# An attention and pooling block on eight cores: the head of the kernel takes keys, values and two query tiles from its own tokens first, and the halo tokens last

## The chip, the cores and the metric

The kernel runs on the 8 cores of one Trainium2 chip, each with its own share of the tokens. A time is microseconds (us) on the device, for the slowest core. The times shown are a median of three runs, and one more execution was profiled.

## The reference, cut to what matters

One encoder layer over 4096 tokens of width 1024: RMSNorm of `x`, one input projection into `[q | k | v | z_attn | u_pool | z_pool | g_attn | g_pool]`, windowed attention (128 tokens to either side, 8 query heads on 2 key/value heads), a pooling branch, two branch projections under gates, an output projection with residual, and a final RMSNorm.

```python
h = rms_norm(x, norm_g[l])
proj = jnp.einsum('bsd,de->bse', h, w_in[l])
q, k, v, z_a, u_b, z_b, g_a, g_b = jnp.split(proj, offsets, axis=-1)
attn = windowed_gqa(q, k, v, attn_sink[l]) * jax.nn.silu(z_a)
...
x = x + jnp.einsum('bsd,de->bse', merged, w_out[l])
return rms_norm(x, final_norm_g)
```

A query needs keys and values of its neighbours within 128 tokens, so a core with 512 tokens of its own needs keys and values for 128 more on either side: the 256 halo tokens.

## The kernel before

Each core holds 512 own tokens and 256 halo tokens (`OWN`, `halo`), with the model width on the partitions in 8 chunks of 128 (`KD`). Products are made in three passes of split numbers: a value is cut into a high and a low part, and `passes` issues high times high, high times low and low times high. ScalarE (ACT) makes the high part by a copy, VectorE (DVE) the low part by a subtraction. The input projection is cut into tiles of 128 output columns (`TILES`: k, v, q0 to q3, za0 to za3, and so on), each with a weight tile of 128x1024.

SyncE (SP) issues the loads, in an order written out by hand, from the first weight pieces and input chunks on. Every engine works through its own list in order, and semaphores tie the lists together.

The head. For input chunk k (`load_input`, 128x768), ACT makes `h_hi` (`input_hi`), DVE `h_lo` (`input_lo`), and TensorE (PE) adds the chunk's part of k and v, for own tokens (512 columns) and halo tokens (256 columns) side by side (`own_and_halo`). Beside it, from chunk 3 on, goes one chunk of q0 (`first_queries`). These three weight tiles come in pieces (`EARLY_PIECES`, `split_early`). Ahead of the head, PE runs warm-up products on `ident` (L1752 in the rows).

The norm. The input is not normalised ahead of the projection: ACT squares the chunks (`input_square`), DVE adds them (`add_square`), and when the sum is there as two parts (`sum_hi`, `sum_lo`), PE sums over the partitions (`reduce_squares`), DVE and GpSimd (POOL) make 1/rms from it (`mean_squares`, `x_rstd`), DVE widens it (`widen_rstd`), PE turns it (`turn_rstd`), and ACT keeps it as `rstd_row` (`keep_rstd`). Only then can DVE read k, v and q0 out of their PSUM banks, each multiplied by it (`read_dense`).

The tiles behind the head. PE does q1 (five chunks), `reduce_squares`, the rest of q1, one chunk of q2, `turn_rstd`, seven chunks of q2, q3, `turn_v`, and goes on with za0. `dense` waits, ahead of a tile's first chunk, for the split of its weight tile (`split_lo`) and for the reading of the tile that had its PSUM bank before. The weight tile of a later tile is split in `split`, whose place in the lists of ACT and DVE is fixed by `AHEAD` = 3: the split of tile w+3 stands behind the work for tile w. So DVE's list has, in this order: split of q1 (in the head's list), `sum_lo`, split of q2, `mean_squares`, `widen_rstd`, reading of k, reading of v, reading of q0, split of q3. ACT's list has `sum_hi`, split of q2, `keep_rstd`, split of q3.

```python
split(INDEX[("v", 0)] + AHEAD)
mean_squares()
widen_rstd()
read_dense(("k", 0))
read_dense(("v", 0))
for j in range(4):
    read_dense(("q", j))
    split(INDEX[("q", j)] + AHEAD)
```

In the rows, `arena_f` is the input as loaded or k and v as read, `raw` the weight tile as loaded, `w_hi` and `w_lo` its parts, `arena_r` among others the parts of the sum of squares. L706 is `input_hi`, L712 `split_early` on ACT, L610 and L972 `split` on ACT and DVE, L1162 `sum_lo`, L1203 the reading of a query tile, L1501 to L1503 the three passes, L1534 and L1536 `own_and_halo`, L1578 and L1579 `reduce_squares`, L1585 `turn_rstd`.

Of the kernel before, what the change touches and what calls it, by code (L numbers as in the profile page):

```python
# [24 lines left out]
P = 128  # L25
# [83 lines left out]
EARLY_TILE = {"k": 0, "v": 1, "q": 2}  # L109
EARLY_CHUNKS = {"k": 2, "v": 2, "q": 4}  # L110
CONSTANTS_AT = INDEX[("za", 0)]
# [15 lines left out]
def build(nc, x, x_t, w_in_t, w_ab_t, w_out_t, pool_w, norm_g_t, final_g, consts, out):  # L127
    with ExitStack() as ctx:
# [48 lines left out]

        xt = arena_f[:, 0:KD * HT].rearrange("p (k t) -> p k t", k=KD)
        k_t = arena_f[:, 0:HT]
        v_t = arena_f[:, HT:2 * HT]  # L180
# [55 lines left out]
        def halo(a):  # L236
            return a.rearrange("p (b t) -> p b t", t=P)[:, 0:NT:NT - 1, :]

        def turned_at(m):
            return turned_halo[:, m // (NT - 1), :] if m in (0, NT - 1) else turned_own[:, m - 1, :]  # L240
# [9 lines left out]
        xt_in = [sem(f"xt_in{k}") for k in range(KD)]  # L250
        early_in = {piece: sem(f"early_in_{piece[0]}{piece[1]}") for piece in EARLY_PIECES}
        raw_in = [sem(f"raw_in{i}") for i in range(RAWS)]
# [140 lines left out]
        def _(sp):  # L393
# [22 lines left out]
            def load_input(k):  # L416
                sp.dma_start(xt[:, k, :], x_t[k]).then_inc(xt_in[k], 16)

# [16 lines left out]
            load_input(3)  # L435
            load_early(("k", 2))
            load_early(("v", 2))
            load_input(4)
            load_early(("q", 1))
            load_input(5)  # L440
            load_early(("k", 3))
            load_early(("v", 3))
            load_input(6)
            load_input(7)
            for w in range(EARLY, NW):
                if w == CONSTANTS_AT:
                    load_constants()
                if w == FINAL_GAIN_AT:
                    load_final_gain()
                for i in range(4):  # L450
                    if w != TOKENS_AT[i]:
                        continue
                    if i == 0:
# [6 lines left out]
                    sp.dma_start(xs[:, 2 * i:2 * i + 2, :],  # L460
                                 x_t[2 * i:2 * i + 2, :, OWN].rearrange("k p t -> p k t"))\
# [134 lines left out]
        def _(act):  # L596
# [107 lines left out]
            def input_hi(k):  # L704
                act.wait_ge(xt_in[k], 16)
                nc.scalar.activation(h_hi[:, k, :], xt[:, k, :], ACT.Copy,  # L706
                                     scale=g_col[:, k:k + 1]).then_inc(h_hi_done, 1)

            def split_early(piece):
# [4 lines left out]
            def input_square(k):  # L714
                act.wait_ge(h_lo_done, k + 1)
                nc.scalar.activation(xt[:, k, :], xt[:, k, :], ACT.Square).then_inc(squared, 1)

# [16 lines left out]
            split_early(("v", 0))  # L734
            input_hi(1)
            split_early(("k", 1))
            split_early(("v", 1))
            input_hi(2)
            split_early(("q", 0))
            input_square(0)  # L740
            input_hi(3)
            split_early(("k", 2))
            split_early(("v", 2))
            input_square(1)
            input_hi(4)
            split_early(("q", 1))
            input_square(2)
            input_hi(5)
            split_early(("k", 3))
            split_early(("v", 3))  # L750
            input_square(3)
            input_hi(6)
            input_hi(7)
            input_square(4)
            input_square(5)
            split(INDEX[("k", 0)] + AHEAD)
            input_square(6)
            input_square(7)
            scale_distances()

            def sum_hi():
                act.wait_ge(summed, KD - 1)
                nc.scalar.activation(ss_hi, ssq, ACT.Copy).then_inc(ss_hi_done, 1)

# [199 lines left out]
        def _(dve):  # L964
# [146 lines left out]
            def input_lo(k):  # L1111
                dve.wait_ge(h_hi_done, k + 1)
                nc.vector.scalar_tensor_tensor(h_lo[:, k, :], xt[:, k, :], g_col[:, k:k + 1],
                                               h_hi[:, k, :].bitcast(F32), ALU.mult,
                                               ALU.subtract).then_inc(h_lo_done, 1)

            def add_square(k):
# [3 lines left out]
                nc.vector.tensor_tensor(ssq, xt[:, 0, :] if k == 1 else ssq, xt[:, k, :],  # L1121
                                        ALU.add).then_inc(summed, 1)
# [13 lines left out]
            split_early(("v", 0))  # L1136
            input_lo(1)
            split_early(("k", 1))
            split_early(("v", 1))
            input_lo(2)  # L1140
            split_early(("q", 0))
            input_lo(3)
            split_early(("k", 2))
            split_early(("v", 2))
            dve.wait_ge(warmed, 1)
            add_square(1)
            input_lo(4)
            split_early(("q", 1))
            add_square(2)
            input_lo(5)  # L1150
            split_early(("k", 3))
            split_early(("v", 3))
            add_square(3)
            input_lo(6)
            input_lo(7)
            split(INDEX[("k", 0)] + AHEAD)
            for k in range(4, KD):
                add_square(k)

# [338 lines left out]
        def _(pe):  # L1498
# [30 lines left out]
            def head():  # L1529


                def own_and_halo(t, k, w_part, h_part, start, stop):
                    stationary = w_part[:, INDEX[t], k * P:(k + 1) * P]
                    nc.tensor.matmul(bank[DENSE_BANK[t]][:, :], stationary, h_part[:, k, OWN], start=start,  # L1534
                                     stop=stop)
                    return nc.tensor.matmul(halo_bank[t[0]].rearrange("p (b t) -> p b t", b=2),  # L1536
                                            stationary, halo(h_part[:, k, :]), start=start and t[0] == "k",
                                            stop=stop, skip_group_check=True)

                tiles = (("k", 0), ("v", 0))  # L1540

                def high_keys_and_values(k):
                    pe.wait_ge(h_hi_done, k + 1)
                    for t in tiles:
                        pe.wait_ge(split_hi, early_split(t[0], k))
                        own_and_halo(t, k, w_hi, h_hi, k == 0, False)

                def low_keys_and_values(k):
                    pe.wait_ge(h_lo_done, k + 1)
                    for t in tiles:  # L1550
                        own_and_halo(t, k, w_hi, h_lo, False, False)
                    for t in tiles:
                        pe.wait_ge(split_lo, early_split(t[0], k))
                        ins = own_and_halo(t, k, w_lo, h_hi, False, k == KD - 1)
                        if k == KD - 1:
                            ins.then_inc(tile_done, 1)

                def first_queries(k):
                    pe.wait_ge(split_lo, early_split("q", k))
                    dense(("q", 0), range(k, k + 1))  # L1560

                for k in range(KD):
                    high_keys_and_values(k)
                    if k >= 3:
                        first_queries(k - 3)
                    low_keys_and_values(k)
                first_queries(KD - 3)
                first_queries(KD - 2)
                first_queries(KD - 1)

            def reduce_squares():
# [3 lines left out]
                for m in range(NT):  # L1575
                    tok = slice(m * P, (m + 1) * P)
                    dst = ssq_bank[:, 8 * m:8 * m + 8]
# [308 lines left out]
```

## Time and profile before

| | us |
|---|---|
| three runs, median (lowest to highest) | 336.43 (336.25 to 337.50) |
| the profiled execution, its own time | 337.34 |
| its span, slowest core (core 2) | 335.2 |
| its spans, all eight cores | 332.4 to 335.2 |

The span is from the first to the last instruction of a core; 2.14 us of the profiled time lie outside the slowest span. A row of a timeline gives the start and the duration of an instruction (or of several, with their count), and in square brackets how long its engine sat idle before it and what ended that.

### The profile page before, as it was taken

The page shows a single profiled execution, that of the slowest core. Times are in us where ns is not written, and L with a number is a line of the kernel's source. Part 1 is how long each engine was busy: PE and PEld are TensorE (multiplying, and loading weights), DVE is VectorE, ACT ScalarE, POOL GpSimd, SP SyncE. Part 2 cuts the span into 40 slices and gives each one's busy share as a digit, 9 for nine tenths or more (in the row PEclk, how much of TensorE's full clock was granted, in tenths as well). Part 3 has the DMA queues.
Part 4 walks back from the last instruction along what each step waited for, and adds up shares of the span by engine and source line. Part 5 has one row for each costly group of instructions (what it writes and reads, how often), then busy time and mean ns, then how long its engine had stood idle before and what let it go on. Part 6 is the DMA issues. An engine that isn't in the chain of part 4 may idle for free.

```text
span 335.2 us, 4971 instructions; the slowest of 8 cores (332.4 to 335.2 us)
## 1 busy us (share of the span) xinstructions
PE 325.4 (97%) x1822; PEld 281.2 (84%) x1822; DVE 250.8 (75%) x445; ACT 190.7 (57%) x364; POOL 46.5 (14%) x46
## 2 busy tenths in 40 slices
PE   6999999999999999999999999999999999999992
PEld 2888878889898998988778899998989999888881
DVE  1798289757698989988689988999979766613445
ACT  3798097337678878787397444564546353321222
POOL 2003100000204537157330000000000000000010
PEclk9799999999999999999999999999999999999997
DMA  7966123221102031012683131275162448200113
GB/s 157 294 193 240 63 66 126 69 80 56 61 4 63 11 126 63 20 53 65 232 247 149 64 125 44 75 260 190 65 195 77 161 114 236 100 2 0 63 63 125
DMA packets 13207, 36.79 MB, mean 110 GB/s; under 512 B 1664, under 2 KB 3328, under 8 KB 13184
## 3 DMA queue, kind: packets, MB, share of 16 engines
q1 hardware_dynamic: 12896, 36.29, 33.4%
q8 instruction: 14, 0.23, 0.3%
q10 hardware_dynamic: 288, 0.20, 0.2%
q14 instruction: 9, 0.07, 0.1%
HBM read 34.38 MB, written 2.10 MB: 109 GB/s over the span
## 4 chain that ended last, share of the span: by engine, by line
PE 92%; issue 3%; DMA 2%; DVE 1%; ACT 1%; POOLq 0%; POOL 0%; SPq 0%; ACTq 0%; DVEq 0%
PE bank L1501 19%; PE bank L1503 19%; PE bank L1502 19%; PE bank L1657 6%; PE bank L1658 6%; PE bank L1655 6%; PE bank L1534 4%; PE bank L1623 3%; PE bank L1608 2%; DMA arena_f<-in_x_t 2%; PE bank L1536 2%; PE bank L1610 2%; PE bank L1636 2%; PE bank L1635 2%; DVE w_lo L972 0%
## 5 line engine op out<-in xcount | busy, mean ns | idle before, releaser
L1501 PE MATMUL bank<-h_hi,w_hi 128*128 128x512 f32 (+1 forms) x192 | 69.9, 364 | 0.1
L1502 PE MATMUL bank<-h_lo,w_hi 128*128 128x512 f32 (+1 forms) x192 | 68.8, 358 | 0.0
L1503 PE MATMUL bank<-h_hi,w_lo 128*128 128x512 f32 (+1 forms) x192 | 68.8, 358 | 0.0
L972 DVE TENSOR_TENSOR w_lo<-raw,w_hi 128x1024 fp32r<-128x1024 f32 (+1 forms) x33 | 40.6, 1241 | 22.2 <-ACT w_hi L610 22.2
L1501 PEld LDWEIGHTS bank<-h_hi,w_hi 128*128 128x128 f32 x192 | 36.2, 189 | 5.7 <-DVE w_lo L972 0.8
L1503 PEld LDWEIGHTS bank<-h_hi,w_lo 128*128 128x128 f32 x192 | 36.2, 189 | 5.7
L1658 PE MATMUL bank<-h_hi,w_lo 128*128 128x256 f32 x144 | 40.6, 282 | 0.0
L1657 PE MATMUL bank<-h_lo,w_hi 128*128 128x256 f32 x144 | 40.6, 282 | 0.0
L1655 PE MATMUL bank<-h_hi,w_hi 128*128 128x256 f32 x144 | 40.5, 281 | 0.0
L1502 PEld LDWEIGHTS bank<-h_lo,w_hi 128*128 128x128 f32 x192 | 36.2, 189 | 4.7
L610 ACT ACTIVATE w_hi<-raw 128x1024 fp32r<-128x1024 f32 (+1 forms) x33 | 31.2, 958 | 14.6 <-PE bank L1503 14.5
L1655 PEld LDWEIGHTS bank<-h_hi,w_hi 128*128 128x128 f32 x144 | 27.1, 188 | 0.6
L1657 PEld LDWEIGHTS bank<-h_lo,w_hi 128*128 128x128 f32 x144 | 27.1, 188 | 0.6
L1658 PEld LDWEIGHTS bank<-h_hi,w_lo 128*128 128x128 f32 x144 | 27.1, 188 | 0.0
L1503 PE MATMUL bank<-w_hi,arena_r 128*128 128x512 f32 (+1 forms) x68 | 25.9, 382 | 0.0
L1501 PE MATMUL bank<-w_hi,arena_r 128*128 128x512 f32 (+1 forms) x68 | 25.9, 381 | 0.0
L1502 PE MATMUL bank<-w_lo,arena_r 128*128 128x512 f32 (+1 forms) x68 | 25.9, 381 | 0.0
L592 POOL TENSOR_TENSOR y_rstd<-y_ms,minus_half 128x1 f32<-128x1 f32 x4 | 2.2, 550 | 157.5 <-DVE y_ms L1368 152.1
L1270 DVE CUSTOM_DVE_ANT_0 arena_f<-bank,bias 128x384 f32<-128x384 f32 x32 | 17.1, 553 | 7.7 <-PE bank L1610 7.0
L981 DVE TENSOR_TENSOR w_lo<-raw,w_hi 128x512 fp32r<-128x512 f32 x30 | 20.4, 684 | 3.2 <-ACT w_hi L625 3.1
L625 ACT ACTIVATE w_hi<-raw 128x512 fp32r<-128x512 f32 x30 | 18.7, 622 | 6.4 <-PE bank L1658 4.8
L625 ACT ACTIVATE w_hi<-u 128x512 fp32r<-128x512 f32 x24 | 14.9, 625 | 12.8 <-PE bank L1503 10.5
(176 smaller groups left out, 723.8 us busy)
## 6 DMA issues: line engine op xcount, KB each, us to landing
raw<-in_w_in SPq DMA_DIRECT2D x31, 512.0 KB, 3.9
raw<-in_w_ab SPq DMA_DIRECT2D x8, 512.0 KB, 4.5
raw<-in_w_out SPq DMA_DIRECT2D x8, 512.0 KB, 4.8
arena_f<-in_x_t SPq DMA_DIRECT2D x8, 384.0 KB, 9.7
arena_f<-in_x_t SPq DMA_DIRECT2D x4, 512.0 KB, 5.5
arena_f<-in_x SPq DMA_DIRECT2D x4, 512.0 KB, 5.6
out<-arena_f SPq DMA_DIRECT2D x6, 256.0 KB, 2.0
raw<-in_w_in SPq DMA_DIRECT2D x8, 128.0 KB, 8.2
```

Of the source, the lines that this page charges most:

```text
L610: nc.scalar.activation(w_hi[:, tile_slot(t), 0:n], raw[:, w % RAWS, 0:n], ACT.Copy).then_inc(split_hi, 1)
L625: nc.scalar.activation(operand(n)[0], operand_source(j, kind), ACT.Copy).then_inc(op_hi, 1)
L972: nc.vector.tensor_tensor(w_lo[:, tile_slot(t), 0:n], raw[:, w % RAWS, 0:n], w_hi[:, tile_slot(t), 0:n].bitcast(F32), ALU.subtract).then_i ...
L981: nc.vector.tensor_tensor(lo, operand_source(j, kind), hi.bitcast(F32), ALU.subtract).then_inc(op_lo, 1)
L1270: nc.vector.tensor_tensor_reduce(p[:, n % 2, j, :], bank[j % 2][:, 0:3 * P], bias[:, kv * G + j, :], 1.0, -3.0e38, ALU.add, ALU.max, row_m ...
L1501: nc.tensor.matmul(dst, a[0], b[0], start=start, stop=False)
L1502: nc.tensor.matmul(dst, a[0], b[1], start=False, stop=False)
L1503: return nc.tensor.matmul(dst, a[1], b[0], start=False, stop=stop)
L1534: nc.tensor.matmul(bank[DENSE_BANK[t]][:, :], stationary, h_part[:, k, OWN], start=start, stop=stop)
L1655: nc.tensor.matmul(dst, hi[:, cols], m_hi, start=start and k == 0, stop=False, skip_group_check=True)
L1657: nc.tensor.matmul(dst, hi[:, cols], m_lo, start=False, stop=False, skip_group_check=True)
L1658: ins = nc.tensor.matmul(dst, lo[:, cols], m_hi, start=False, stop=k == 3, skip_group_check=True)
```

## The change

The head takes four tiles instead of three, k, v, q0 and q1, and only own tokens with each input chunk. The inputs in memory are laid out anew, own tokens first and the halo's 256 behind them; each chunk is loaded as 128x512, and the halo tokens follow behind the last chunk and the last weight piece, in four loads of two chunks. Their high and low parts, squares and products with k and v (`halo_keys_and_values`) come behind the last chunk's, ahead of the last chunk of q0 and q1. The pieces of q0 become 128x256, and q1 comes in such pieces too. `reduce_squares` stands right behind the head, and `turn_rstd` behind six chunks of q2.

```diff
-EARLY = 3
-EARLY_PIECES = (("k", 0), ("v", 0), ("k", 1), ("v", 1), ("q", 0), ("k", 2), ("v", 2), ("q", 1), ("k", 3), ("v", 3))
+EARLY = 4
+EARLY_PIECES = tuple((kind, i) for i in range(4) for kind in ("k", "v", "q0", "q1"))
+EARLY_CHUNKS = {"k": 2, "v": 2, "q0": 2, "q1": 2}
...
             def load_input(k):
-                sp.dma_start(xt[:, k, :], x_t[k]).then_inc(xt_in[k], 16)
+                sp.dma_start(xt_own[:, k, :], x_t[k][:, 0:T]).then_inc(xt_in[k], 16)
+
+            def load_halo(i):
+                sp.dma_start(xt_halo[:, 2 * i:2 * i + 2, :],
+                             x_t[2 * i:2 * i + 2, :, T:HT].rearrange("k p t -> p k t")).then_inc(halo_in[i], 16)
...
             load_input(1)
+            load_early(("q0", 0))
+            load_early(("q1", 0))
             load_early(("k", 1))
             load_early(("v", 1))
             load_input(2)
-            load_early(("q", 0))
             load_input(3)
...
             load_input(7)
+            load_early(("q0", 3))
+            load_early(("q1", 3))
+            for i in range(4):
+                load_halo(i)
```

In ACT's list:

```diff
+            split_early(("q0", 3))
+            split_early(("q1", 3))
             input_square(4)
+            for k in range(KD):
+                input_halo_hi(k)
             input_square(5)
-            split(INDEX[("k", 0)] + AHEAD)
             input_square(6)
             input_square(7)
+            halo_squares()
             scale_distances()
```

In DVE's list:

```diff
+            add_square(4)
+            for k in range(KD):
+                input_halo_lo(k)
+            add_square(5)
+            add_square(6)
+            add_square(7)
+            add_halo_squares()
-            split(INDEX[("k", 0)] + AHEAD)
```

On PE, in `head`:

```diff
+                def halo_keys_and_values(k):
+                    pe.wait_ge(halo_lo_done, k + 1)
+                    for t in tiles:
+                        beside(t, k, w_hi, h_hi, k == 0 and t[0] == "k", False)
+                        beside(t, k, w_hi, h_lo, False, False)
+                        ins = beside(t, k, w_lo, h_hi, False, k == KD - 1)
                         if k == KD - 1:
                             ins.then_inc(tile_done, 1)
...
                 for k in range(KD):
+                    if k >= 2:
+                        first_queries(k - 2)
+                        second_queries(k - 2)
                     high_keys_and_values(k)
-                    if k >= 3:
-                        first_queries(k - 3)
                     low_keys_and_values(k)
-                first_queries(KD - 3)
                 first_queries(KD - 2)
+                second_queries(KD - 2)
+                for k in range(KD):
+                    halo_keys_and_values(k)
                 first_queries(KD - 1)
+                second_queries(KD - 1)
```

On PE, behind the head:

```diff
             head()
-            dense(("q", 1), range(0, 5))
             reduce_squares()
-            dense(("q", 1), range(5, KD))
-            dense(("q", 2), range(0, 1))
+            dense(("q", 2), range(0, 6))
             turn_rstd()
-            dense(("q", 2), range(1, KD))
+            dense(("q", 2), range(6, KD))
             dense(("q", 3))
             turn_v()
```

Left out of this diff: the reordering of the other `input_square`, `add_square` and `split_early` calls to the new order of the loads, and the places where the new layout of `x_t` is read. The lists of ACT and DVE from `sum_hi` and `sum_lo` on are not changed.

## Rows read from the trace of the kernel before

**Rows 1.** The page's chain that ended last, shares by engine.

```profile
PE 92%; issue 3%; DMA 2%; DVE 1%; ACT 1%; POOLq 0%; POOL 0%; SPq 0%; ACTq 0%; DVEq 0%
```

**Rows 2.** Spans and mean granted TensorE clock of two cores.

```profile
core 2: 335.2 us, clock 0.988
...
core 6: 334.5 us, clock 0.996
```

**Rows 3.** Timeline of PE, core 6, to 46 us: start, duration, instruction, [idle before].

```profile
1.60 5.49 PE L1752 MATMUL bank<-scratch,ident 128*128 128x512 f32 x6 [1.60 <-POOL ident L486]
...
12.87 0.50 PE L1534 MATMUL bank<-h_hi,w_hi 128*128 128x512 f32 x1 [0.92 <-ACT h_hi L706]
...
15.83 0.50 PE L1534 MATMUL bank<-h_hi,w_hi 128*128 128x512 f32 x1 [0.25 <-ACT h_hi L706]
...
45.21 0.50 PE L1501 MATMUL bank<-h_hi,w_hi 128*128 128x512 f32 x1
```

**Rows 4.** Timeline of PE, core 2, to 46 us.

```profile
8.26 0.50 PE L1534 MATMUL bank<-h_hi,w_hi 128*128 128x512 f32 x1 [1.36 <-ACT h_hi L706]
...
36.24 0.17 PE L1578 MATMUL bank<-ones_r,arena_r 128*128 128x8 f32 x1
...
37.49 0.48 PE L1501 MATMUL bank<-h_hi,w_hi 128*128 128x512 f32 x1
...
40.36 0.82 PE L1585 MATMUL bank<-ident,u 128*128 128x128 f32 x6
40.93 0.48 PE L1501 MATMUL bank<-h_hi,w_hi 128*128 128x512 f32 x1
...
42.40 0.40 PE L1501 MATMUL bank<-h_hi,w_hi 128*128 128x512 f32 x1
...
45.92 0.50 PE L1501 MATMUL bank<-h_hi,w_hi 128*128 128x512 f32 x1
```

**Rows 5.** Core 2, one window: length, busy PE PEld DVE ACT POOL, PEclk, DMA, GB/s.

```profile
9.95:13.35 3.40, 3.40 (x12) 2.81 (x11) 1.89 (x5) 1.46 (x3) 0.00 (x0) 0.51 0.87 256
```

**Rows 6.** Timeline of ACT, core 6, 4 to 15 us.

```profile
9.90 0.42 ACT L712 ACTIVATE w_hi<-raw 128x256 fp32r<-128x256 f32 x1 [0.42 <-DMA raw<-in_w_in]
11.88 0.93 ACT L706 ACTIVATE h_hi<-arena_f,g_col 128x768 fp32r<-128x768 f32 x1 [1.56 <-DMA arena_f<-in_x_t]
13.43 0.63 ACT L712 ACTIVATE w_hi<-raw 128x512 fp32r<-128x512 f32 x1 [0.62 <-DMA raw<-in_w_in]
```

**Rows 7.** Timeline of PE, core 2, 200 to 202 us (a run of 256-column matmuls).

```profile
200.41 0.28 PE L1655 MATMUL bank<-k_lo,w_hi 128*128 128x256 f32 x1
...
201.82 0.39 PE L1501 MATMUL bank<-po_hi,w_hi 128*128 128x512 f32 x1
```

**Rows 8.** Timeline of DVE, core 2, 31 to 47 us.

```profile
31.75 0.96 DVE L1162 TENSOR_TENSOR arena_r<-scratch,arena_r 128x768 fp32r<-128x768 f32 x1 [0.92 <-ACT arena_r L763]
...
44.06 0.68 DVE L1203 SCALAR_TENSOR_TENSOR scratch<-bank,rstd_row 128x512 f32<-128x512 f32 x1
44.65 1.21 DVE L972 TENSOR_TENSOR w_lo<-raw,w_hi 128x1024 fp32r<-128x1024 f32 x1
```

**Rows 9.** Timeline of ACT, core 2, 31 to 47 us.

```profile
41.97 1.06 ACT L610 ACTIVATE w_hi<-raw 128x1024 fp32r<-128x1024 f32 x1
```

**Rows 10.** Timeline of PE, core 2, its last matmul.

```profile
328.40 0.28 PE L1503 MATMUL bank<-w_hi,arena_r 128*128 128x256 f32 x1
```

**Rows 11.** Core 2, the window in which the granted clock falls behind it.

```profile
330.75:331.00 0.25, 0.00 (x0) 0.00 (x0) 0.00 (x0) 0.00 (x0) 0.24 (x1) 0.69 0.00 0
```

**Rows 12.** Timeline of PE, core 7, its last matmul.

```profile
326.06 0.28 PE L1503 MATMUL bank<-w_hi,arena_r 128*128 128x256 f32 x1
```

**Rows 13.** Core 7, the window in which the granted clock falls behind it.

```profile
331.25:331.50 0.25, 0.00 (x0) 0.00 (x0) 0.00 (x0) 0.00 (x0) 0.00 (x0) 0.97 1.02 367
```

**Rows 14.** Core 6, two windows with smaller and with whole-tile loads.

```profile
14.00:16.00 2.00, 1.75 (x9) 1.30 (x10) 0.88 (x2) 1.96 (x5) 0.00 (x0) 1.00 1.06 381
26.00:28.00 2.00, 2.00 (x13) 1.78 (x12) 1.90 (x3) 2.00 (x5) 0.00 (x0) 1.00 1.02 398
```

More of the change, by code:

```diff
@@ L250, in build @@
         xt_in = [sem(f"xt_in{k}") for k in range(KD)]
-        early_in = {piece: sem(f"early_in_{piece[0]}{piece[1]}") for piece in EARLY_PIECES}
+        halo_in = [sem(f"halo_in{i}") for i in range(4)]
+        halo_hi_done = sem("halo_hi_done")
+        halo_lo_done = sem("halo_lo_done")
+        halo_squared = sem("halo_squared")
+        halo_summed = sem("halo_summed")
+        early_in = {piece: sem(f"early_in_{piece[0]}_{piece[1]}") for piece in EARLY_PIECES}
         raw_in = [sem(f"raw_in{i}") for i in range(RAWS)]
@@ L705, in input_hi, with input_halo_hi, halo_squares @@
                 act.wait_ge(xt_in[k], 16)
-                nc.scalar.activation(h_hi[:, k, :], xt[:, k, :], ACT.Copy,
+                nc.scalar.activation(h_hi[:, k, OWN], xt_own[:, k, :], ACT.Copy,
                                      scale=g_col[:, k:k + 1]).then_inc(h_hi_done, 1)
+            def input_halo_hi(k):
+                act.wait_ge(halo_in[k // 2], 16)
+                nc.scalar.activation(halo(h_hi[:, k, :]), in_two(xt_halo[:, k, :]), ACT.Copy,
+                                     scale=g_col[:, k:k + 1]).then_inc(halo_hi_done, 1)
+            def halo_squares():
+                act.wait_ge(halo_lo_done, KD)
+                nc.scalar.activation(xt_halo, xt_halo, ACT.Square).then_inc(halo_squared, 1)
             def split_early(piece):
@@ L715, in input_square @@
                 act.wait_ge(h_lo_done, k + 1)
-                nc.scalar.activation(xt[:, k, :], xt[:, k, :], ACT.Square).then_inc(squared, 1)
+                nc.scalar.activation(xt_own[:, k, :], xt_own[:, k, :], ACT.Square).then_inc(squared, 1)
             def scale_distances():
@@ L735, in _ @@
             input_hi(1)
+            split_early(("q0", 0))
+            split_early(("q1", 0))
             split_early(("k", 1))
@@ L1140, in _ @@
             input_lo(2)
-            split_early(("q", 0))
             input_lo(3)
+            split_early(("q0", 1))
+            split_early(("q1", 1))
             split_early(("k", 2))
             split_early(("v", 2))
+            input_lo(4)
+            input_lo(5)
             dve.wait_ge(warmed, 1)
             add_square(1)
[L1147 to L1150, printed above, removed]
+            split_early(("q0", 2))
+            split_early(("q1", 2))
             split_early(("k", 3))
             split_early(("v", 3))
-            add_square(3)
+            add_square(2)
             input_lo(6)
             input_lo(7)
-            split(INDEX[("k", 0)] + AHEAD)
-            for k in range(4, KD):
-                add_square(k)
+            add_square(3)
+            split_early(("q0", 3))
+            split_early(("q1", 3))
+            add_square(4)
[5 more added lines that the diff above has]
+            add_halo_squares()
             def sum_lo():
@@ L1529, in head, with own, beside @@
             def head():
[L1532 to L1538, printed above, removed]
+                def own(t, k, w_part, h_part, start, stop):
+                    return nc.tensor.matmul(bank[DENSE_BANK[t]][:, :], w_part[:, INDEX[t], k * P:(k + 1) * P],
+                                            h_part[:, k, OWN], start=start, stop=stop)
+                def beside(t, k, w_part, h_part, start, stop):
+                    return nc.tensor.matmul(in_two(halo_bank[t[0]]), w_part[:, INDEX[t], k * P:(k + 1) * P],
+                                            halo(h_part[:, k, :]), start=start, stop=stop,
+                                            skip_group_check=True)
                 tiles = (("k", 0), ("v", 0))
@@ L1545, in high_keys_and_values @@
                         pe.wait_ge(split_hi, early_split(t[0], k))
-                        own_and_halo(t, k, w_hi, h_hi, k == 0, False)
+                        own(t, k, w_hi, h_hi, k == 0, False)
                 def low_keys_and_values(k):
@@ L1864 @@
         first = c * T
-        x_t = padded[first:first + HT].T.reshape(KD, P, HT)
+        near = padded[first:first + HT].T
+        x_t = np.concatenate([near[:, OWN], near[:, 0:P], near[:, P + T:HT]], axis=1).reshape(KD, P, HT)
         mask = np.array([[MASKED if c == 0 else 0.0, MASKED if c == CORES - 1 else 0.0]], np.float32)
```

70 lines of the change are left out of this document (50 added, 20 removed).

## The prediction

> **What bounds the kernel now.** I read the chain that ended last first: PE holds 92% of it [rows 1], so what counts is when PE runs and at which clock. Next the spans by core [rows 2], then PE's timeline of the slowest cores. On core 6 PE starts its warm-up products at 1.60 us, they last 5.49 us, and the head follows at 7.09 without a gap. It then idles twice for ACT's `h_hi`, 0.92 and 0.25 us, because input chunk 2 (and 3) came late [rows 3]; ACT itself sat idle 1.56 us until chunk 2 landed at 11.88 [rows 6]. From there to q3's first matmul at 45.21, and to the end of the matmuls, PE waits for nothing that the waits show: the rest of core 6 is its span 334.5 less 45.21, 289.3 us [rows 2, 3]. Core 2 gives the same rest, 335.2 less 45.92, 289.3 [rows 2, 4]. So a core's time is set by when it reaches q3, and the cores differ by their first 15 us alone. Core 2 is the slowest of this execution because it began late, at 8.26 after 1.36 us idle [rows 4], and then ran 3.40 us at a granted clock of 0.51, the lower of the two levels (1.2 GHz) [rows 5]: 3.40 times 0.49, 1.67 us lost. The profiled execution took 337.34 us for a span of 335.2, so 2.14 us lie around the span; core 6's path, 334.5 + 2.14 = 336.6, is the better match for the median of the three runs, 336.43. I make the sum on core 6.
>
> **The change part by part.**
>
> *The same products in another order, price nothing on PE.* k and v keep their 96 matmuls of 512-column and 256-column width, q0 and q1 their 24 each. The halo's 48 matmuls of 256 columns now stand alone instead of between wide ones. Twelve such matmuls in a row took 201.82 less 200.41, 1.41 us [rows 7], 0.118 each, so nothing between them is left for a weight load to show; 48 of them are 5.6 us, in either order.
>
> *The start, a gain on the cores that wait for data.* Before chunk 2 PE has as much work as before: 2 chunks of k and v at 512 columns plus one chunk of q0 and q1, instead of 2 chunks with halo (18 widths of 256 columns per chunk before; 12 each now, and 12 for the two query chunks, 36 in both). But chunk 2 now lands behind 1536 KB of loads instead of 1664. On core 6 the 384 KB between v's second piece (9.90) and chunk 2 (11.88) took 1.98 us [rows 6], so 128 KB less is 0.66 us earlier. `input_hi` over 512 columns I price at 0.63, the duration of a 512-column weight piece, instead of 0.93 [rows 6], another 0.30. So chunk 2 starts 0.96 earlier. The 0.25 us for chunk 3 goes as well: one more query chunk stands ahead of it and 512 KB less. Gain 1.2 us. Bounds: nothing (if the smaller pieces come no earlier), and the idle time that is there, 0.92 + 0.25 and one gap of about 0.2 for `h_lo`, 1.4. Before 7.09 nothing can be gained, since the warm-up products hold PE until then [rows 3].
>
> *More and smaller instructions on ACT, DVE and SP, price nothing.* Ten more loads on SP, eight halo parts each on ACT and DVE, eight pieces each for q0 and q1 instead of two and a whole tile, a square over 2048 elements and three additions. A 256-column piece costs 0.42 where a 512-column one costs 0.63 [rows 6], so about 1 us more on each engine, and another of halo squares that stand in series. What hides it: on core 2 `sum_lo` ended at 31.75 + 0.96 = 32.71, and `reduce_squares` began at 36.24 because PE was not there before [rows 4, 8], 3.5 us of cover, of which 1.5 or more stay. With the cover gone, each us late is a us lost. The split of q2 now has to wait until k's halo is done; its two parts take about 1.06 + 1.21 [rows 8, 9], and PE meanwhile has two query chunks (1.4) and `reduce_squares`, 37.49 less 36.24, 1.25 [rows 4]: 2.65 against 2.3, price nothing, at worst 0.5.
>
> *The turn of 1/rms moves up to q3, the large loss.* Between `reduce_squares` and `turn_rstd` PE had four chunks, 40.36 less 37.49, 2.87 us [rows 4]; it now has six, 4.2, so that wait stays hidden. But behind the turn it had seven chunks of q2 ahead of q3, and now two. What q3 waits for is not moved: DVE's split of q3 stands in DVE's list behind the reading of k, v and q0, and all of these wait for the turn. On core 2 the turn began at 40.36, DVE read q0 at 44.06, split q3 from 44.65 to 45.86, and q3 began at 45.92 [rows 4, 8]: 5.56 us behind the turn, with PE busy on seven chunks to the last moment. ACT's half was done at 41.97 + 1.06 [rows 9], long before; DVE sets the time. In the new order PE has, behind the turn's start, the turn (40.93 less 40.36, 0.57) and two chunks (42.40 less 40.93, 1.47) [rows 4], 2.04 us, and then stands until 5.56: a stall of 3.5 us, on every core. k's bank, which q3 takes over, is read ahead of q0's reading at 44.06 [rows 8], so that wait lies inside this one. Queued behind the waiting q3 on PE are `turn_v` and everything after it; DVE and ACT only gain slack, and PE is the bound, so none of it comes back. Bounds: nothing, if the split were ready by 2.04 us; 3.6 if DVE is held up as now.
>
> *The clock behind the stall.* No PE idle of 3.5 us stands in the middle of the trace. Near rows: at the end, the granted clock fell about 2.2 us behind the last matmul's end on core 2 (328.7 to 330.9) [rows 10, 11] and about 5.1 behind it on core 7 (326.3 to 331.5) [rows 12, 13], the shortest and longest of the eight; at the start core 2's fell after a gap of 1.36 us, core 6's did not after 0.92. A stall of 3.5 lies among these, so I take the clock to fall in or behind it. The price is between nothing and the 1.67 us of core 2's slow stretch [rows 5]; part of the slow time may fall into the stall and cost nothing, but the slowest core counts. I take 1.2.
>
> *Sum.* Core 6: 45.21 − 1.2 + 3.5 = 47.5 for q3, + 1.2 for the clock, + 289.3 = 338.0; with 2.14 around it, 340.1. The profiled path of core 6 is 0.2 above the median, so 340.0 us, 3.6 us or 1.1% slower than 336.43.
>
> **The rivals.**
>
> *The stall without the clock.* Same sum less 1.2: 338.8 (338.3 to 339.2). For it: core 6's gaps of 0.92 and 0.25 cost no clock [rows 3]. Against it: the stall is twice the longest idle of those rows and more. The Trainium skill (TensorE: Matmul & The Clock Gate, "Why this matters for your kernels") warns of PE idle gaps in the middle of a kernel, as they drop the clock; by that rule it would be the sum above, 340.0, and not this one. No run so far shows it for such a gap here.
>
> *Not slower: DVE is ahead of q3.* If the split of q3 were done 2.04 us behind the turn, no stall would stand and the start's gain is left: 336.4 − 1.2 = 335.2. It needs DVE to be 3.5 us earlier than its five reading instructions behind `rstd_row` let it; the split follows q0's reading without idle time [rows 8]. Only a list order other than the one read would do it.
>
> *The start does not do what it says.* If the smaller loads bring chunk 2 no earlier, the 1.2 is gone: 341.2. For it: loads of 128 to 256 KB instead of 256 to 384. Against it: core 6 took in 381 GB/s of small pieces from 14 to 16 us and 398 of whole tiles from 26 to 28 [rows 14]. The Trainium skill (DMA: Bandwidth & Descriptors, "Measured") advises large batches since small transfers reach a smaller share of the peak; the trace's two rates, 4% apart, show little of it.
>
> *The sum of squares comes late.* The halo lands last, and its chain (parts, squares, additions, `sum_hi`, `sum_lo`) must end before `reduce_squares`. If it takes 3 us more instead of 2, or the halo lands 1.5 us later than I take it, PE stands there too: 341 to 342.
>
> **How the numbers follow.** Stall with clock 0.62 (339.2 to 340.8), stall without it 0.20 (338.3 to 339.2), start without gain or late sum 0.13 (341 to 342), not slower 0.05 (335.2). The range 338.3 to 341.3 takes in the first two and the lower part of the third, about 0.85. A measurement here can tell about 0.5% from no change, 1.7 us, so slower means above 338.1, faster below 334.75. The first three cases lie above, nearly whole; the last lies inside the band, with a little below if the start gives all of 1.4 and other runs differ. Faster 0.02, same 0.07, slower 0.91.
>
> **What would show it.** In the profile after: PE's largest wait is the first matmul of q3 (L1501's successor or its weight load), 3.5 us, released by DVE's `w_lo`, on all eight cores; 0.51 to 1.0 of granted clock in the few us behind it; PE's first waits for `h_hi` shorter; no wait at `reduce_squares` and none at the first chunk of q2. The forecast is wrong if q3 starts within 3 us of the turn, if the clock stays at 1.00 there (then 338.8), or if PE also waits at `reduce_squares` or in the halo's products.

## The result and the profile after

The changed kernel takes 342.81 us (median; its runs lie between 342.03 and 344.6), beside 336.74 for the kernel before: a ratio of 1.0184 [1.0144, 1.0224], 6 us slower. The forecast had the sign and the place of the loss; 342.8 lies outside its range.

The page after, its chain that ended last by engine (what answers to [rows 1]), and the spans of the fastest and the slowest core of the profiled execution, which took 342.03 us:

```profile
PE 89%; DVE 3%; issue 3%; DMA 2%; SPq 1%; ACT 1%; POOLq 0%; POOL 0%; DVEq 0%; ACTq 0%
```

```profile
core 3: 337.6 us, clock 0.990
core 4: 339.9 us, clock 0.985
```

PE lost three points of the chain and DVE gained two. PE's timeline on core 4 shows where (start, duration, instruction, [idle before <- releaser]); it answers to [rows 3, 4]:

```profile
6.83 0.81 PE L1600 MATMUL bank<-h_hi,w_hi 128*128 128x512 f32 x2 [0.36 <-ACT h_hi L727]
12.66 0.73 PE L1600 MATMUL bank<-h_hi,w_hi 128*128 128x512 f32 x2 [0.31 <-ACT h_hi L727]
...
42.43 0.82 PE L1669 MATMUL bank<-ident,u 128*128 128x128 f32 x6
...
44.24 0.40 PE L1570 MATMUL bank<-h_hi,w_lo 128*128 128x512 f32 x1
48.41 0.79 PE L1568 MATMUL bank<-h_hi,w_hi 128*128 128x512 f32 x1 [3.77 <-DVE w_lo L1011]
49.00 0.63 PE L1569 MATMUL bank<-h_lo,w_hi 128*128 128x512 f32 x1
```

q3's first matmul waits 3.77 us for DVE's `w_lo`, and the same wait stands on all eight cores (3.76 to 3.77). The next matmul starts 0.59 us later, where on core 6 before it was 0.34 (45.21 to 45.55): the clock is down. DVE's timeline of the same core (to set beside [rows 8]):

```profile
39.99 0.56 DVE L1251 COPY u<-x_rstd 128x768 f32<-128x768 f32 x1 [1.47 <-POOL x_rstd L535]
44.68 0.43 DVE L1265 TENSOR_TENSOR arena_f<-bank,rstd_row 128x256 f32<-128x256 f32 x1 [4.13 <-PE bank L1570]
...
46.55 0.68 DVE L1270 SCALAR_TENSOR_TENSOR scratch<-bank,rstd_row 128x512 f32<-128x512 f32 x1
47.15 1.21 DVE L1011 TENSOR_TENSOR w_lo<-raw,w_hi 128x1024 fp32r<-128x1024 f32 x1
```

The split of q3 (L1011) ends at 48.36, 5.93 us behind the turn's start. It doesn't need 1/rms itself, but stands in DVE's list behind five readings that do. Then the windows behind the stall (busy PE, PEld, DVE, ACT, POOL, then PEclk, DMA share, GB/s), core 3 first, then core 4:

```profile
46.00:48.00 2.00, 0.96 (x4) 0.80 (x5) 1.19 (x2) 1.95 (x4) 0.00 (x0) 0.95 0.06 8
48.00:50.00 2.00, 2.00 (x6) 1.54 (x5) 1.96 (x3) 1.96 (x3) 0.00 (x0) 0.50 0.74 250
50.00:52.00 2.00, 2.00 (x8) 1.62 (x7) 1.96 (x4) 1.93 (x4) 0.00 (x0) 0.70 0.03 12
```

```profile
46.00:48.00 2.00, 0.00 (x0) 0.00 (x0) 2.00 (x4) 1.98 (x3) 0.00 (x0) 0.67 0.00 0
48.00:50.00 2.00, 1.59 (x4) 1.30 (x5) 1.18 (x2) 1.95 (x4) 0.00 (x0) 0.50 0.26 53
50.00:52.00 2.00, 2.00 (x7) 1.52 (x6) 1.94 (x4) 1.95 (x3) 0.00 (x0) 0.50 0.57 205
52.00:54.00 2.00, 2.00 (x7) 1.63 (x6) 1.97 (x3) 1.94 (x4) 0.00 (x0) 0.62 0.03 12
```

On both the granted clock is at the lower level for some microseconds. Its price is the span less q3's start, less the 289.3 us of the kernel before [rows 2 to 4]: 1.3 us on core 3 (337.6 less 47.04), 2.2 on core 4 (339.9 less 48.41); over the eight cores 1.2 to 2.6.

Two numbers over a kernel's runs keep what every core pays apart from what only the slowest pays: the span of a run's fastest core (median over the runs), and the slowest core's span less the fastest's (mean). Seven runs of five kernels, in which cores of one die ran at a lower granted clock and the slowest stood 19 to 39 us above the fastest, are left out of the table. The labels are those of the experiments in the next section; each ratio is to the runs of the kernel before in the same group, with its 95% interval.

| kernel | us, median | ratio to before | fastest core | slowest less fastest |
|---|---|---|---|---|
| before (29 runs, second group) | 336.58 | | 332.1 | 2.7 |
| after (4 runs) | 342.81 | 1.0184 [1.0144, 1.0224] | 337.5 | 3.5 |
| before_turn_late | 342.56 | 1.0167 [1.0135, 1.0199] | 336.0 | 4.3 |
| q2_twice | 341.51 | 1.0155 [1.0123, 1.0186] | 335.9 | 3.5 |
| split_q3_early | 340.27 | 1.0121 [1.0097, 1.0145] | 335.0 | 3.6 |
| turn4 | 339.84 | 1.0120 [1.0085, 1.0156] | 334.3 | 4.3 |
| split_q3_early_turn4 | 340.12 | 1.0102 [1.0083, 1.0121] | 334.3 | 3.7 |
| no_stall | 339.59 | 1.0068 [1.0043, 1.0092] | 333.3 | 3.8 |
| no_stall_pairs | 337.98 | 1.0023 [1.0003, 1.0044] | 333.5 | 2.4 |
| no_stall_late_queries | 337.72 | 1.0017 [1.0002, 1.0032] | 333.5 | 2.0 |
| reduce_ahead | 336.93 | 0.9988 [0.9967, 1.0009] | 332.5 | 2.3 |
| reduce_ahead_pairs | 337.44 | 1.0007 [0.9984, 1.0030] | 332.5 | 2.8 |
| before_half_loads | 337.46 | 1.0009 [0.9988, 1.0030] | 333.2 | 2.3 |

The last three ran in a group in which the kernel before took 337.26, with 332.5 for its fastest core and 2.7 between the cores; in the first group (the four with q2_twice, split_q3_early or turn4 in their label) it took 336.41, with 332.1 and 2.4. Of the 6.2 us between the table's first two rows, then, 5.4 are on the fastest core too, and 0.8 on the slowest alone. These 0.8 are not the head's loss alone: the price of the clock, too, differs by core.

### The profile page after: what moved, and what is told of

It reads as the page before. It is cut to its first block, busy times and chain, and to the rows that moved or that the text cites. A ratio compares the mean times of both kernels' runs of the same rounds, so it can differ in the third digit from the quotient of the medians.

```text
span 339.9 us, 5011 instructions; the slowest of 8 cores (337.6 to 339.9 us)
## 1 busy us (share of the span) xinstructions
PE 327.1 (96%) x1822; PEld 281.4 (83%) x1822; DVE 251.8 (74%) x461; ACT 192.5 (57%) x378; POOL 46.2 (14%) x46
## 4 chain that ended last, share of the span: by engine, by line
PE 89%; DVE 3%; issue 3%; DMA 2%; SPq 1%; ACT 1%; POOLq 0%; POOL 0%; DVEq 0%; ACTq 0%
PE bank L1568 19%; PE bank L1569 19%; PE bank L1570 19%; PE bank L1742 6%; PE bank L1741 6%; PE bank L1739 6%; PE bank L1707 3%; PE bank L1600 2%; DMA arena_f<-in_x_t 2%; PE bank L1692 2%; PE bank L1604 2%; PE bank L1720 2%; PE bank L1719 2%; PE bank L1694 2%; DVE w_lo L1011 1%
## 5 line engine op out<-in xcount | busy, mean ns | idle before, releaser
L1568 PE MATMUL bank<-h_hi,w_hi 128*128 128x512 f32 (+1 forms) x192 | 70.9, 369 | 3.8 <-DVE w_lo L1011 3.8
L1569 PE MATMUL bank<-h_lo,w_hi 128*128 128x512 f32 (+1 forms) x192 | 69.8, 363 | 0.0
L1570 PE MATMUL bank<-h_hi,w_lo 128*128 128x512 f32 (+1 forms) x192 | 69.6, 363 | 0.0
L1011 DVE TENSOR_TENSOR w_lo<-raw,w_hi 128x1024 fp32r<-128x1024 f32 (+1 forms) x32 | 38.6, 1217 | 24.2 <-ACT w_hi L631 24.2
L631 ACT ACTIVATE w_hi<-raw 128x1024 fp32r<-128x1024 f32 (+1 forms) x32 | 30.2, 956 | 17.3 <-PE bank L1570 14.5
```

The lines of the kernel that those rows point to most:

```text
L631: nc.scalar.activation(w_hi[:, tile_slot(t), 0:n], raw[:, w % RAWS, 0:n], ACT.Copy).then_inc(split_hi, 1)
L1011: nc.vector.tensor_tensor(w_lo[:, tile_slot(t), 0:n], raw[:, w % RAWS, 0:n], w_hi[:, tile_slot(t), 0:n].bitcast(F32), ALU.subtract).then_i ...
L1568: nc.tensor.matmul(dst, a[0], b[0], start=start, stop=False)
L1569: nc.tensor.matmul(dst, a[0], b[1], start=False, stop=False)
L1570: return nc.tensor.matmul(dst, a[1], b[0], start=False, stop=stop)
```

## The experiments

**The theory and its rivals.** (a) DVE's and ACT's list behind the turn of 1/rms is a chain of fixed length; the turn now has too little of PE's work behind it, and the stall at q3 with the clock behind it is the loss. (b) The head itself costs time. (c) DVE's first reading of k follows q2's last matmul, as its row in the profile names it, and not `rstd_row`.

**The tail, first group.** The split of q3 taken ahead on both engines (split_q3_early):

```
# ACT:  split(q2); split(q3); keep_rstd(); ...       (q3 no longer behind keep_rstd)
# DVE:  mean_squares(); split(q3); widen_rstd(); ... (no longer behind the reading of q0)
```

> The changed kernel, with the two halves of q3's split taken ahead in ACT's and DVE's lists: ACT's right behind the split of q2, DVE's into the 1.47 us in which it waits for POOL. If the stall at q3 and the clock behind it are what the change costs, q3 now waits only for DVE's reading of k (its bank): PE's idle time there falls from 3.77 to 0.6 to 1.1 us, the granted clock stays at 1.00 behind it, and the time is about 337 us (q3 at 45.3 to 45.8 on the slowest core, 289.3 behind it, 2.14 around the span). If the new order of the head is what costs, the time stays above 341.

Measured 340.27, not 337. The wait at q3 fell as expected, to 0.78, but a new one stood one tile on, at za0 (PE's timeline, core 0):

```profile
45.54 0.47 PE L1572 MATMUL bank<-h_hi,w_hi 128*128 128x512 f32 x1 [0.78 <-DVE arena_f L1289]
54.12 0.50 PE L1572 MATMUL bank<-h_hi,w_hi 128*128 128x512 f32 x1 [2.11 <-DVE w_lo L1013]
```

0.78 and 2.11 are 2.9 of the 3.77. The split of za0 stands in the same chain: freeing q3 from it passes the lateness on to the next tile. The expectation had looked at one link only.

The other remedy, the turn earlier (turn4):

```
-            dense(("q", 2), range(0, 6))
+            dense(("q", 2), range(0, 4))
             turn_rstd()
-            dense(("q", 2), range(6, KD))
+            dense(("q", 2), range(4, KD))
```

> The changed kernel with the turn behind four chunks of q2 instead of six, the split of q3 where the change left it. The turn comes 1.4 us earlier. If DVE's first reading of k follows the end of ACT's keeping of rstd_row, the split of q3 and q3 itself come 1.4 to 1.8 us earlier, PE's idle time at q3 falls to about 1.9 to 2.4 us, and the time is 340.4 us if the clock still falls, 338.2 if it does not. If that reading follows q2's last matmul, as the profile names it, nothing moves: idle 3.8, 342.

339.84, between the 338.2 and 340.4 expected without and with the clock's price. The tail alone doesn't make this number: on core 5, the slowest of its profile, PE waited 3.19 us in the head. The tail by itself, on core 0, PE and then the window behind q3's start:

```profile
39.42 0.82 PE L1669 MATMUL bank<-ident,u 128*128 128x128 f32 x6
...
45.40 0.50 PE L1568 MATMUL bank<-h_hi,w_hi 128*128 128x512 f32 x1 [2.39 <-DVE w_lo L1011]
```

```profile
46.00:48.00 2.00, 2.00 (x10) 1.63 (x9) 1.83 (x2) 1.94 (x4) 0.00 (x0) 1.00 0.80 244
```

q3 starts 5.98 us behind the turn, just as on core 4 of the changed kernel, and the wait shrank by the two chunks (3.77 less 2.39 is 1.38). That rules out (c): the chain keeps its distance from the turn, though PE now has four chunks of q2 behind the turn instead of two. On this core the rest is 334.5 less 45.40, 289.1: no price of the clock. On core 6 it is 290.7, behind an idle time of 2.37.

Both remedies together (split_q3_early_turn4):

> As split_q3_early, and the turn of 1/rms stands behind four chunks of q2 instead of six, so four are left behind it (2.8 us and the turn's 0.57). The stall's theory: no wait at q3 at all, clock 1.00, q3 at 43 to 44.9 by the core, 335.0 to 336.3 us: what is left against the kernel before is the head's start, 0 to 1.2 us. If the head costs by itself, 339 or more.

340.12, not 335 to 336. Core 6:

```profile
43.24 0.88 PE L1673 MATMUL bank<-ident,u 128*128 128x128 f32 x6 [0.29 <-DVE u L1253]
...
54.88 0.51 PE L1572 MATMUL bank<-h_hi,w_hi 128*128 128x512 f32 x1 [1.71 <-DVE w_lo L1013]
```

No wait at q3, but still 2.0 us: 0.29 at the turn and 1.71 at za0. The fastest core stands 2.2 above before; and the slowest core stands 3.7 above the fastest, a second loss, to which these two waits of the tail don't add, as all eight cores have them.

The clock by itself, with work put into the stall (q2_twice):

```
+            for k in range(6):       # q2's first six chunks, computed once more behind the turn
+                passes(bank[DENSE_BANK[("q", 2)]][:, :], w_at(INDEX[("q", 2)], k), ..., k == 0, k == 5)
             turn_rstd()
-            dense(("q", 2), range(6, KD))
+            dense(("q", 2))
```

> The changed kernel, in which PE computes the first six chunks of q2 twice: once ahead of the turn, and again behind it with the last two. PE then has 5.6 us of products and the turn's 0.57 behind the turn's start, so it works where it stood, and q3 starts at the same time as in the changed kernel or 0.2 us later. If the clock behind the stall is a cost of its own, the granted clock stays at 1.00 and the time falls by 1.2 to 2.5 us, to 339.7 to 340.8. If the clock costs nothing, 342 to 342.9.

341.51, above the expected 339.7 to 340.8: the slowest core stands 3.5 above the fastest, as in the changed kernel. On the fastest core the span is 1.6 lower than there (335.9 against 337.5) with q3 at nearly the same time (46.97 on core 4, the fastest of its profile, against 47.02). Core 0, windows around q3's start:

```profile
46.00:48.00 2.00, 2.00 (x10) 1.58 (x10) 1.38 (x2) 1.98 (x3) 0.00 (x0) 1.00 0.00 0
48.00:50.00 2.00, 2.00 (x10) 1.62 (x9) 1.78 (x2) 1.94 (x4) 0.00 (x0) 1.00 0.81 248
```

PE is busy throughout at 1.00. So the clock is a cost of its own, about 1.6 us on the fastest core.

**Head and tail apart, second group.** The tail alone, in the kernel before (before_turn_late):

```
             dense(("q", 1), range(5, KD))
-            dense(("q", 2), range(0, 1))
+            dense(("q", 2), range(0, 6))
             turn_rstd()
-            dense(("q", 2), range(1, KD))
+            dense(("q", 2), range(6, KD))
```

> The kernel before with its head unchanged; only the turn of 1/rms moved behind five more chunks of q2, so that two are left ahead of q3: the tail of the change alone. The stall's theory: a wait of 3.5 to 3.9 us at q3 and a granted clock of 0.50 for 3.4 to 6.8 us behind it, 1.2 to 2.5 us more; 341.0 to 342.5 us. If the stall were owed to the head, 338 or less.

342.56, as much as the whole change and at the upper end of what was expected. The stall is 3.35 to 3.37 on every core, and the clock behind it is where the cores differ, besides their starts (PE of core 7 waited 2.07 us in its head). PE of core 3 and a window behind it, then the same of core 7:

```profile
47.29 0.50 PE L1501 MATMUL bank<-h_hi,w_hi 128*128 128x512 f32 x1 [3.36 <-DVE w_lo L972]
```

```profile
48.00:50.00 2.00, 2.00 (x11) 1.61 (x10) 1.91 (x2) 1.94 (x4) 0.00 (x0) 1.00 0.72 252
```

```profile
50.01 0.80 PE L1501 MATMUL bank<-h_hi,w_hi 128*128 128x512 f32 x1 [3.37 <-DVE w_lo L972]
```

```profile
50.00:52.00 2.00, 2.00 (x5) 1.61 (x6) 1.22 (x2) 1.96 (x3) 0.00 (x0) 0.50 0.53 166
```

Core 3 pays nothing for the clock (336.4 less 47.29 is 289.1), core 7 pays 2.3 (341.6 less 50.01 is 291.6), behind the same idle time.

The head alone: the changed kernel with both splits ahead and the turn behind four chunks (no_stall).

```
# ACT:  split(q2); split(q3); split(za0); keep_rstd(); ...
# DVE:  split(q2); mean_squares(); split(q3); widen_rstd(); split(za0); read k, v, ...
```

> The changed kernel with the splits of q3 and of za0 both taken ahead of the turn's chain in ACT's and DVE's lists, and the turn behind four chunks of q2. In the run with q3's split early and the turn at four, 1.7 us of waiting had moved on to za0's first matmul and 0.3 stood at the turn. If the chain behind the turn is what was paid there, za0's wait goes, cores without a late start end at a span of about 332.4 as in the kernel before, and what is left against the kernel before is the head alone: 337.6 to 338.2 us if the slowest core's start is 1.2 us worse than before, 335.0 to 336.4 if the head costs nothing or gains.

339.59, above both ranges. The wait at za0 is gone, and the fastest core is at 333.3: two waits are left there, 0.3 at the turn and this one at the attention's second score, put down to DVE's list once more (core 1; 0.85 on core 0, the fastest):

```profile
79.27 0.44 PE L1698 MATMUL bank<-arena_r,qa 128*128 128x384 f32 x1 [0.86 <-DVE row_max L1340]
```

But the slowest core is 3.8 above the fastest, where the kernel before has 2.7. ACT of core 1 in the head, and PE's wait for it:

```profile
8.13 0.77 ACT L742 ACTIVATE w_hi<-raw 128x256 fp32r<-128x256 f32 x2 [0.16 <-DMA raw<-in_w_in]
12.14 0.81 ACT L742 ACTIVATE w_hi<-raw 128x256 fp32r<-128x256 f32 x2 [3.23 <-DMA raw<-in_w_in]
13.19 1.34 ACT L727 ACTIVATE h_hi<-arena_f,g_col 128x512 fp32r<-128x512 f32 x2 [0.24 <-DMA arena_f<-in_x_t]
```

```profile
13.96 1.22 PE L1606 MATMUL bank<-h_hi,w_hi 128*128 128x512 f32 x2 [2.56 <-ACT h_hi L727]
```

```profile
14.00:16.00 2.00, 2.00 (x5) 1.52 (x6) 2.00 (x5) 2.00 (x6) 0.00 (x0) 0.50 1.06 372
```

ACT stood 3.23 us for the second pieces of k and v, which it takes ahead of chunk 2; the loads of q0 and q1 now stand ahead of these. Chunk 2 itself was late as well: ACT waited another 0.24 for it. PE waited 2.56, and here the clock fell. Cores 5 and 6 waited 2.78 and 3.02, their clock stayed at 1.00, and their spans are 336.8 and 337.5. SP's issuing was not what held these loads: on core 1 it had issued q0's and q1's first and k's and v's second pieces, four loads, by 4.39 us, and chunks 2 and 3 by 5.34:

```profile
2.55 1.84 SPq L422 DMA_DIRECT2D raw<-in_w_in  x4
4.44 0.90 SPq L426 DMA_DIRECT2D arena_f<-in_x_t  x2
```

Two remedies for the head. In pairs (no_stall_pairs): one load for the pieces of two tiles.

```
-            load_early(("q0", 0))
-            load_early(("q1", 0))
+            load_pair("q0", 0)      # raw[:, 2:4, 0:256] <- both tiles, 256 KB
```

> As no_stall, and the early pieces of k and v (all but the first) and of q0 and q1 are loaded in pairs, one load of 256 KB for two of 128 KB. The same bytes and the same order; SP issues chunk 2 as its seventh load instead of its ninth, at about 3.5 us instead of 4.4. If SP's issuing makes chunk 2 late, it lands up to 0.9 us earlier on the cores that wait for it, and the time is about 337 or less. If the transfers themselves are what is late, the time is that of no_stall within 0.4 us.

337.98, between the two cases expected; the difference between the cores fell to 2.4, with the order of the loads unchanged. Late queries (no_stall_late_queries): k and v of chunk 2 first.

```
-            load_early(("q0", 0)); load_early(("q1", 0)); load_early(("k", 1)); load_early(("v", 1)); load_input(2)
+            load_early(("k", 1)); load_early(("v", 1)); load_input(2); load_early(("q0", 0)); load_early(("q1", 0))
# and so for the later pieces, in ACT's and DVE's lists, and on PE:
-                    if k >= 2:  first_queries(k - 2); second_queries(k - 2)
+                    if k >= 3:  first_queries(k - 3); second_queries(k - 3)
```

> As no_stall, and q0's and q1's pieces stand behind input chunk 2 in SP's, ACT's and DVE's lists, and PE takes their products one chunk later (behind chunk 2's keys and values, as the kernel before did with q0). 1024 KB of loads stand ahead of chunk 2 instead of 1280. If the bytes ahead of chunk 2 make the slowest core late, its wait there falls below the 1.5 us of the runs so far, the granted clock stays up in the head, and the time is 335.4 to 336.8. If not, 337.6 or more, with the wait moved to the queries' pieces.

337.72, by its time the worse of the two cases expected; but the difference between the cores is 2.0, the smallest of all, with the fastest core at 333.5 as in the run with pairs. What keeps the time up is on every core. On core 7, the slowest of its profile, the waits are small, and the clock stays at 1.00:

```profile
10.58 0.74 PE L1607 MATMUL bank<-h_hi,w_hi 128*128 128x512 f32 x2 [0.54 <-ACT h_hi L728]
12.95 0.51 PE L1575 MATMUL bank<-h_hi,w_hi 128*128 128x512 f32 x1 [0.39 <-DVE w_lo L1188]
```

**The chain mended, third group.** What is left to no_stall_late_queries against the kernel before are the two waits of the tail (0.3 and 0.85). So the reduction goes ahead of the last two query chunks (reduce_ahead):

```
                 for k in range(KD):
                     halo_keys_and_values(k)
+                reduce_squares()
                 first_queries(KD - 1); second_queries(KD - 1)
# then q2 0:3, turn_rstd(), q2 3:8
# DVE:  mean_squares(); split(q2); widen_rstd(); split(q3); split(za0); read k, v, ...
```

> As no_stall_late_queries, with the reduction of the squares taken right behind the halo's products, ahead of the two query chunks that followed them, the turn behind three chunks of q2 (five behind it), and in DVE's list the mean square first, then the split of q2, then the widening, then the splits of q3 and za0 (beside which POOL's power took 2.26 us instead of 1.35). In no_stall 0.3 us of waiting stood at the turn and 0.85 at the attention's second score. If both were the chain behind the turn, they go: the fastest core from a span of 333.5 to about 332.3, and with the late queries' difference of 2.0 between the slowest and the fastest core, 336.2 to 336.6 us, level with the kernel before. If they stay, 337.7.

336.93, 0.9988 [0.9967, 1.0009] beside a kernel before at 337.26 in this group: level with it, and 1.9% below the changed kernel by the two ratios. The fastest core stands where the kernel before has it, and PE's waits beyond the warm-up on core 0 are two:

```profile
9.96 0.73 PE L1607 MATMUL bank<-h_hi,w_hi 128*128 128x512 f32 x2 [0.22 <-ACT h_hi L728]
...
74.34 0.44 PE L1702 MATMUL bank<-arena_r,qa 128*128 128x384 f32 x1 [0.15 <-DVE row_max L1341]
```

With pairs as well (reduce_ahead_pairs):

> reduce_ahead with the early pieces loaded in pairs. If pairs help on their own as they did in no_stall_pairs, the slowest core stands less than 2.0 us behind the fastest, 335.4 to 336.2 us; if late queries and pairs mend the same wait, 336.2 to 336.6.

337.44, 1.0007 [0.9984, 1.0030]: pairs add nothing on top of late queries. And the number of loads, tried in the kernel before (before_half_loads):

```
-                sp.dma_start(xt[:, k, :], x_t[k])
+                for cols in (slice(0, HT // 2), slice(HT // 2, HT)):
+                    sp.dma_start(xt[:, k, cols], x_t[k][:, cols])
```

> The kernel before with each input chunk loaded as two loads of 192 KB instead of one of 384: the same bytes in the same order, eight more issues on SP, and half the length in each row that is moved. If more and smaller loads are what makes the changed head late on the slowest core, this kernel gets slower too: the slowest core stands 3.5 to 4 us behind the fastest instead of 2.7, 337.4 to 338 us. If only the bytes ahead of chunk 2 count, 336.5 as before.

1.0009 [0.9988, 1.0030], the cores 2.3 apart: eight more and shorter loads don't make the slowest core late, though the fastest stands 0.7 higher (333.2 against 332.5). So the number of loads alone doesn't explain the head's loss. Where the queries' pieces stand does bear on it (3.8 to 2.0), but late queries moved them in SP's, ACT's, DVE's and PE's lists at once, and no run tells these apart. Pairs took most of the loss away without that (3.8 to 2.4). What makes the early transfers of the changed head slower on some cores stays open.

## Why the prediction was wrong, step by step

- *What bounds the kernel.* Held: PE's waits, one clock stretch and the start of each core account for the spans before and after.
- *The same products in another order, nothing; more and smaller instructions, nothing.* Held, with nine more loads instead of the ten that it counted. No wait stands at `reduce_squares` or at q2's first chunk in the changed kernel.
- *The start, 1.2 us gained.* This failed. Cores 4 and 7 reach q3 last in the profiled execution. ACT takes chunk 2 there at 11.89 and 12.07, as core 6 did at 11.88 before [rows 6], although 128 KB less stand before its end, and PE's first product with it starts at 12.66 and 12.85 instead of 12.87 [rows 3]: 0 to 0.2 us earlier, not 0.96. Only the 0.25 for chunk 3 went. Less their stall the two cores reach q3 at 44.64 and 44.89, 0.6 and 0.3 ahead of core 6's 45.21; the fastest core, which had no wait to lose, gains nothing (47.02 less 3.77 is 43.25, before 43.34). Over the runs the new head costs: in no_stall, where it stands nearly alone, the slowest core is 3.8 behind the fastest instead of 2.7. The step counted bytes to the end of chunk 2 at the rate of one core and one execution; from 8 to 10 us the eight cores of the changed kernel's profile took in 188 to 357 GB/s. The rival that the start does not do what it says (341.2) had this half right, and gave it no loss.
- *The stall, 3.5 us.* 3.77: the mechanism, the place and the releaser held. DVE's split of q3 lay 5.93 us behind the turn, not 5.5. In 0.42 of it DVE stood longer between ACT's end of `rstd_row` and its own first reading.
- *The clock, 1.2 us, at most 1.67.* Too small, and the upper bound was no bound. It was read from a slow stretch of 3.40 us [rows 5]; on cores 1, 4 and 5 the stretch is twice as long, and the price 2.2 to 2.6. In three of the four runs the slowest core has a mean granted clock of 0.980 to 0.985, where these three have 0.985 and 0.986; in the fourth it has 0.990. The Trainium skill (TensorE: Matmul & The Clock Gate, "Why this matters for your kernels") warns of the drop behind idle gaps in the middle of a kernel; seven cores of before_turn_late agree, and its core 3, at 1.00 behind 3.36 us of idle time, does not.
- *The sum.* The forecast for the profiled execution was 340.1, measured 342.03. Its slowest core reaches q3 at 48.41 instead of 47.5 (0.4 of it the longer stretch behind the turn, the rest the start), and needs 291.5 behind it instead of 290.5 (the clock). The median is 0.8 higher still: in the other three runs the slowest core's span is 340.2 to 342.5, in the profiled one 339.9. No trace of these three shows whether that is the start or the clock. The misses of start, clock and stall all went the same way; the largest are the start and the clock.
- *"None of it comes back", and DVE and ACT gain slack.* True of the changed kernel, but it hid the lesson of split_q3_early: in the kernel before, too, the chain behind the turn ends just in time (its split of za0 is ready 11.5 us behind the turn by the rows of core 2, where PE comes at 11.8: 50.67 + 1.21 and 52.17, less the turn's 40.36). The wait is for the chain, and q3 is only its first link.

## What to carry to other kernels

When an instruction that starts a chain on other engines is moved later, count how much of the bound engine's work is left behind it, for every link of that chain and not only the next: mending the first wait of 3.8 us brought up one of 2.1 at the next tile (split_q3_early). Price an idle gap of the bound engine with its clock, and that by a range (nothing to 2.6 us here). On eight cores read the fastest core and the difference to the slowest apart: tail and head were two losses, and only that split showed the second.

## What the runs showed of the hardware

*The clock after an idle time isn't a function of its length alone.* Idle times of 2.39 and 3.36 us left it at 1.00 on core 0 of turn4 and core 3 of before_turn_late; 2.37 and 3.37 on other cores of the same runs cost 1.4 and 2.3 us. In no_stall 2.56 brought it down and 3.02 did not.

*POOL's power is held up by DVE.* Alone it took 1.35 us (the changed kernel, core 3, first row), beside DVE's split of q3 2.26 (no_stall, core 3, second row):

```profile
37.22 1.35 POOL L535 TENSOR_TENSOR x_rstd<-x_ms,minus_half 128x6 f32<-128x6 f32 x1 [3.15 <-DVE x_ms L1245]
```

```profile
37.73 2.26 POOL L535 TENSOR_TENSOR x_rstd<-x_ms,minus_half 128x6 f32<-128x6 f32 x1 [2.94 <-DVE x_ms L1248]
```

So the 1.47 us in which DVE waited for POOL were not free: a split put there cost 0.91 us of POOL's time. The Trainium skill (SBUF — State Buffer, "Who interferes with whom") says that a DVE instruction with two inputs in SBUF contends with a GpSimd instruction that reads SBUF; the trace agrees.

*Neighbouring cores get the early data unevenly.* In no_stall cores 0 and 1 took in, from 8 to 12 us (core 0, then core 1):

```profile
8.00:12.00 4.00, 4.00 (x18) 2.97 (x17) 2.74 (x6) 1.96 (x5) 0.00 (x0) 1.00 0.89 263
```

```profile
8.00:12.00 4.00, 3.40 (x15) 2.30 (x13) 1.42 (x3) 0.77 (x2) 0.00 (x0) 1.00 0.93 207
```

From 12 to 16 it is the other way round, 286 and 359. The core with 207 is the one that waited for k, v and chunk 2. Which of the two comes second differs from run to run: in the changed kernel's profile core 0 took in 208 from 8 to 10 us and core 1 317. The Trainium skill (HBM Reference, "Specifications (TRN2)") says that the two cores of a pair share one bandwidth. These rows fit that, but no run here loads one core alone to show it.

*Open: 0.42 us in front of DVE's first reading.* It begins 0.10 us behind ACT's end of `rstd_row` in the kernel before, in before_turn_late and where the split of q3 was taken ahead (39.50 to 39.60 on core 0 before), but 0.52 behind it in the changed kernel, turn4 and q2_twice (43.43 to 43.95 on core 0 after), with the same waits in front of it. No run was made to tell why.
